# Sparse attention on one core: rotations moved off TensorE, gains folded into weights, another order of the projections

## The chip, the core and the metric

One core of a Trainium2 chip runs the whole program. The metric is the device time of one execution in microseconds (us). Engines are TensorE (PE), VectorE (DVE), ScalarE (ACT) and GpSimd (POOL); SyncE (SP) issues the weight transfers.

## The reference

Two transformer blocks on 512 tokens of width 1024, 16 heads of 64. What the change touches is the second layer of the first block, an attention with three branches over shared keys and values. Its core, cut:

```python
hn = rms_norm(h, kv_norm)
kv = (hn @ w_kv).reshape(b, s, 3, 2, NSA_KV_GROUPS, HEAD_DIM)
hid = jax.nn.gelu(jnp.einsum('bncgf,cfe->bncge', blk, cmp_w1))
cmp = jnp.einsum('bncge,ced->bncgd', hid, cmp_w2)
k_slc, v_slc = partial_rope(kv[:, :, 1, 0]), kv[:, :, 1, 1]
k_win, v_win = partial_rope(kv[:, :, 2, 0]), kv[:, :, 2, 1]
...
proj = h @ w_q
q = proj[..., :NSA_HEADS * DH].reshape(b, s, NSA_HEADS, DH)
gates = jax.nn.sigmoid((proj[..., NSA_HEADS * DH:] + gate_b).astype(jnp.float32)).reshape(b, s, 3, NSA_HEADS)
q_rot = partial_rope(q)
...
out = jnp.einsum('bsch,bschd->bshd', gates.astype(o.dtype), o).reshape(b, s, NSA_HEADS * DH)
return out @ w_o
```

`o` holds the compressed branch (31 compressed tokens, plain q), the selected branch (with 8 blocks of 64 keys and up to 16 chosen, all are) and the window branch (512 wide, so causal). `partial_rope` turns 16 of a head's 64 columns: x1 cos - x2 sin and x2 cos + x1 sin. `h` is normed with one gain for w_kv (`kv`) and another for w_q (`mix1`), from the same tensor.

## The kernel before

Activations are held turned (features on partitions, 8 tiles of 128) in `x_res`, the full rows of 512 tokens in the columns. Each projection is a sequence of blocks of weights, 1 MB each (`in_wstream`, 159 in all). SP loads a block into `w_raw`, in two buffers; ACT rounds it to `w_hi` (L508) and DVE takes the rest, `w_lo` (L513); `three` then makes each fp32 product of three (L527 to L529). The split of block n+1 starts on ACT when the products of block n-1 are done, and DVE follows. Besides that, each engine has a hand-written order of its own, and semaphores tie them.

A block of queries or keys is 2 tiles x 8 x 3 products of 128x512; of values (`tensor_block_N`) 96 products of 256 columns; a squeeze block (`tensor_compress`, the first product of the compression's MLP) 24 of 256; the gate 24 of 512. The order before: keys (4 blocks), two values blocks, four squeeze blocks, four blocks of queries, gate. Between the blocks stand pairs of rotations: TensorE multiplies the head's columns by a 128x128 matrix `rot1` (L1925, two fp32 products to a pair shown as x4 instructions), and DVE makes cosine product, sine product and sum (L1932, L1934, L1937). `scalar_resplit` and `vector_resplit` (L481, L486) write the input again, with the gain of `mix1`, behind the squeeze blocks.

The attention runs in units, 9 to each of 4 groups: one of compressed scores, then for two pairs of heads the units (half, branch). Step m issues on TensorE `scores(m)`, `values(m-4)`, `turn(m-3)` (transposes of the probabilities). ACT does exponentials (L1802), copies half of the turned ones (L1814), `cmpT` (L1811) and `o_hi` (L1820); DVE masks and takes the largest (L1853, it also moves the scores out of PSUM), copies the other half (L1878), inverses and `o_lo`; POOL scales (L1909). `scores(m+1)` waits until DVE has taken the largest of m (`n_mx`).

In the second block of the model the same kind of rotation is done with ACT copies (L1949), a cosine product on DVE (L1958) and a sine product and a sum on POOL (L1965, L1968).

## Time and profile before

| | |
|---|---|
| median of three runs | 2036.76 us (2034.79 to 2038.66) |
| profiled execution | 2036.7 us, span 2034.9 us, mean granted clock 0.989 |
| busy PE, DVE, ACT, POOL | 1969.0, 1373.1, 855.1, 243.6 us |
| values and rotations | from 648.96 us |
| squeeze blocks end, queries begin | 695.26 us |
| end of the gate block's products | 752.80 us |
| compressed scores begin | 758.03 us |
| scores of the attention's ninth step | 787.20 us |

Times inside the profile are counted from the start of the span. An engine's busy time does not say what limits the program; where PE is idle in a window, the row behind the gap says which event ended it. The granted clock is a mean; 1.00 is 2.4 GHz and 0.50 is 1.2 GHz.

### The profile page before, as it was taken

The numbers are of one execution on the slowest core, as the hardware profiler recorded it, in microseconds if no ns is written. First come the engines' busy times: TensorE is split into PE (matmuls) and PEld (weight loads), VectorE is DVE, ScalarE is ACT, GpSimd is POOL, SyncE is SP. The second block draws the span as 40 slices with busy tenths as digits, with TensorE's granted clock in tenths as the row PEclk, the third lists the DMA queues.
The fourth block names the chain that finished last, engine by engine and source line by source line (L and its number), as shares of the span: only waits on it lengthen the run. The fifth ranks groups of instructions, "written<-read, shape, count | busy, mean of one in ns | idle before, by whom it ended". The sixth has DMA issues, their size and how long they took to land.

```text
span 2034.9 us, 28447 instructions
## 1 busy us (share of the span) xinstructions
PE 1969.0 (97%) x11614; PEld 1665.9 (82%) x11614; DVE 1373.1 (67%) x1850; ACT 855.1 (42%) x1252; POOL 243.6 (12%) x315
## 2 busy tenths in 40 slices
PE   7999999999999899999999999998899999999998
PEld 6886789999888776778898998886688778999896
DVE  5347477677773787766877777778674358677774
ACT  3226453343442416654434333675652235343432
POOL 1010000000002115540000000073600300000001
PEclk9999999999999999999999999999999999999999
DMA  5220123323234340003232323231134122323231
GB/s 197 102 85 1 62 83 104 104 85 123 83 104 145 124 124 2 2 1 104 86 122 83 107 101 104 88 104 53 43 104 166 42 76 90 104 87 121 83 109 57
DMA packets 30012, 181.36 MB, mean 89 GB/s; under 512 B 4737, under 2 KB 5889, under 8 KB 9409
## 3 DMA queue, kind: packets, MB, share of 16 engines
q1 hardware_dynamic: 27072, 172.22, 24.9%
q0 software_dynamic: 1952, 6.03, 1.1%
q8 instruction: 90, 1.47, 0.3%
q10 hardware_dynamic: 864, 1.36, 0.2%
q14 instruction: 34, 0.27, 0.0%
HBM read 172.78 MB, written 2.10 MB: 86 GB/s over the span
## 4 chain that ended last, share of the span: by engine, by line
PE 89%; DVE 5%; ACT 2%; issue 2%; POOL 1%; DMA 0%; POOLq 0%; ACTq 0%; DVEq 0%
PE ps L527 26%; PE ps L528 26%; PE ps L529 26%; PE ps L1731 2%; PE ps L1767 2%; PE ps L1748 2%; PE ps L1084 1%; PE ps L1070 1%; DVE w_lo L513 1%; ACT leftT L1135 1%; DVE f_probs L1565 1%; PE ps L1233 1%; PE ps L1211 1%; DVE x_res L474 0%; PE ps L1925 0%
## 5 line engine op out<-in xcount | busy, mean ns | idle before, releaser
L527 PE MATMUL ps<-o_hi,w_hi 128*128 128x512 f32 x1024 | 401.4, 392 | 6.8 <-DVE o_lo L1315 2.5
L528 PE MATMUL ps<-o_lo,w_hi 128*128 128x512 f32 x1024 | 399.5, 390 | 0.0
L529 PE MATMUL ps<-o_hi,w_lo 128*128 128x512 f32 x1024 | 399.1, 390 | 0.0
L508 ACT ACTIVATE w_hi<-w_raw 128x2048 fp32r<-128x2048 f32 x120 | 229.6, 1913 | 370.6 <-PE ps L529 364.9
L527 PE MATMUL ps<-h_hi,w_hi 128*128 128x512 f32 (+1 forms) x960 | 345.3, 360 | 12.9 <-DVE h_lo L318 9.3
L528 PE MATMUL ps<-h_lo,w_hi 128*128 128x512 f32 (+1 forms) x960 | 342.2, 356 | 0.0
L529 PE MATMUL ps<-h_hi,w_lo 128*128 128x512 f32 (+1 forms) x960 | 342.1, 356 | 0.0
L513 DVE TENSOR_TENSOR w_lo<-w_raw,w_hi 128x2048 fp32r<-128x2048 f32 x120 | 278.5, 2321 | 71.8 <-ACT w_hi L508 71.6
L527 PEld LDWEIGHTS ps<-o_hi,w_hi 128*128 128x128 f32 x1024 | 192.7, 188 | 47.5 <-DVE o_lo L1315 3.3
L529 PEld LDWEIGHTS ps<-o_hi,w_lo 128*128 128x128 f32 x1024 | 192.7, 188 | 40.7
L528 PEld LDWEIGHTS ps<-o_lo,w_hi 128*128 128x128 f32 x1024 | 192.9, 188 | 38.3 <-issue 0.2
L527 PEld LDWEIGHTS ps<-h_hi,w_hi 128*128 128x128 f32 x960 | 182.4, 190 | 42.0 <-issue 12.4
L528 PEld LDWEIGHTS ps<-h_lo,w_hi 128*128 128x128 f32 x960 | 182.5, 190 | 27.8 <-issue 1.2
L529 PEld LDWEIGHTS ps<-h_hi,w_lo 128*128 128x128 f32 x960 | 182.4, 190 | 25.9
L842 ACT ACTIVATE w_hi<-w_raw 128x1024 fp32r<-128x1024 f32 x39 | 41.4, 1062 | 294.0 <-PE ps L529 294.0
L928 DVE TENSOR_TENSOR hid_buf<-ps,first_product 128x512 f32<-128x512 f32 x39 | 27.0, 692 | 191.8 <-PE ps L529 191.8
L527 PE MATMUL ps<-tok_hi,sum_hi 128*128 128x256 f32 x468 | 132.4, 283 | 0.0
L528 PE MATMUL ps<-tok_lo,sum_hi 128*128 128x256 f32 x468 | 132.4, 283 | 0.0
L529 PE MATMUL ps<-tok_hi,sum_lo 128*128 128x256 f32 x468 | 132.4, 283 | 0.0
L959 DVE TENSOR_TENSOR x_res<-ps,x_res 128x1024 f32<-128x1024 f32 x78 | 91.8, 1215 | 3.5 <-PE ps L529 3.5
L832 ACT ACTIVATE hid_buf<-hid_buf 128x1024 f32<-128x1024 f32 x48 | 50.9, 1060 | 93.9 <-DVE hid_buf L936 93.9
L527 PEld LDWEIGHTS ps<-tok_hi,sum_hi 128*128 128x128 f32 x468 | 89.9, 192 | 0.0
(350 smaller groups left out, 3448.4 us busy)
## 6 DMA issues: line engine op xcount, KB each, us to landing
w_raw<-in_wstream SPq DMA_DIRECT2D x159, 1024.0 KB, 4.9
x_res<-in_xT SPq DMA_DIRECT2D x4, 512.0 KB, 4.6
e_cmp<-kv_nat POOLq DMA_DIRECT2D x8, 128.0 KB, 6.7
k_slc<-kv_nat POOLq DMA_DIRECT2D x8, 128.0 KB, 2.7
k_win<-kv_nat POOLq DMA_DIRECT2D x8, 128.0 KB, 7.5
mem_in<-in_memT POOLq DMA_DIRECT2D x1, 1024.0 KB, 5.1
out_T<-x_res SPq DMA_DIRECT2D x4, 256.0 KB, 2.2
out_T<-x_res ACTq DMA_DIRECT2D x4, 256.0 KB, 2.8
```

The source lines that it names most:

```text
L508: act.activation(w_hi[:, par, :, :], w_raw[:, par, :, :], ACT.Copy).then_inc(hi_ready, 1)
L513: dve.tensor_tensor(w_lo[:, par, :, :], w_raw[:, par, :, :], f32(w_hi[:, par, :, :]), ALU.subtract).then_inc(split_ready, 1)
L527: pe.matmul(o, l_hi, r_hi, start=first, stop=False)
L528: pe.matmul(o, l_hi, r_lo, start=False, stop=False)
L529: return pe.matmul(o, l_lo, r_hi, start=False, stop=last)
L832: act.activation(hid_buf[:, :, :], hid_buf[:, :, :], ACT.Square).then_inc(hid_y, 1)
L842: act.activation(w_hi[:, par, 4:8, :], w_raw[:, par, 4:8, :], ACT.Copy).then_inc(plain_high, 1)
L928: dve.tensor_tensor(q[:, 0:2, :], two(low), twice(first_product[:, :]), ALU.add).then_inc(product_added, 1)
L959: dve.tensor_tensor(x[:, t:t + 2, :], ps[:, bank:bank + 2, :], x[:, t:t + 2, :], ALU.add).then_inc(tile_free, 1)
L1731: mm = pe.matmul(ps[:, 2 * i + e, 0:w], q_rot[r, p, P * t:P * t + P], n_keys[br][r, g, 0:w], start=True, stop=True)
L1748: mm = pe.transpose(flat[:, c:c + P], n_probs[:, n % 4, e, at:at + P], ident[:, :])
L1767: mm = pe.matmul(ps[rows(e), 7, P * t:P * t + P], n_values[br][:, j, HD * g:HD * g + HD], n_probsT[:, n % 2, e, P * m:P * m + P], start=False,
```

## The change

1. Twenty products of a zero tile (`warm`) stand ahead of the first block.
2. The norm of `kv` writes its output without gain, once; the gains of `kv` and `mix1` are multiplied into the weights of eleven blocks (`GAINED`) as they are split, in 8 parts of 256 columns, 4 of 512 for the values, 8 of 64 for the gate. TensorE may begin a block when half its parts are ready. The re-split of x goes.
3. The 15 blocks stand in a new order: keys, V0, C00, V1, C01, gate, Q0, C10, Q1, C11, Q2, Q3 (V values, C squeeze, Q queries). The two values blocks are products of 512 columns, accumulated over both blocks. The gate has 64 output rows; its sigmoid is computed while Q0 and Q1 run.
4. Rotations are done by four ACT copies with a sign, a DVE product and POOL product and sum. Two of the twelve turn each pair of key tiles (0 to 3), two the tiles of Q0 (4, 5), all within the projections; six stand at steps 5, 8, 11, 14, 17 and 20 of the attention (`TURN_AT`). The columns of each head are permuted in the weights to suit.
5. The first group of the attention begins with two key units, and its compressed unit is third. `scores(0)` lies between the two tiles of Q3 in other banks (`n_early` holds its probabilities). The compressed contribution to the values comes at the third unit of a pair.

```diff
-STAGES = [("sb_qkv", 12), ("sb_o", 4), ("mlp0", 32), ("kv", 6), ("cmp", 4), ("q", 4), ("gate", 1), ("nsa_o", 4),
+STAGES = [("sb_qkv", 12), ("sb_o", 4), ("mlp0", 32), ("kv", 15), ("nsa_o", 4),
...
+KEYS = FIRST["kv"]
+VALUES = (KEYS + 4, KEYS + 6)
+SQUEEZE = ((KEYS + 5, KEYS + 7), (KEYS + 10, KEYS + 12))
+GATE = KEYS + 8
+QUERIES = (KEYS + 9, KEYS + 11, KEYS + 13, KEYS + 14)
+GAINED = [KEYS, KEYS + 1, KEYS + 2, KEYS + 3, VALUES[0], VALUES[1], GATE, *QUERIES]
...
+            kv=norm(b["kv"] - 4, [x_split(None)], [(x, S, None, acc)], "TN"),
...
+        def tensor_idle(pe, rows, n):
+
+            for _ in range(n):
+                pe.matmul(ps[:, IDLE_BANK, :], rows[:, 0:P], rows, start=True, stop=True)
...
-        def scalar_resplit(act):
...
-        def vector_resplit(dve):
...
+        def gained_parts(blk):
+
+            g = g_of("kv" if blk < GATE else "mix1")
+            if blk in VALUES:
+                k0 = 4 * VALUES.index(blk)
+                return [(S * k, S, g[:, k0 + k:k0 + k + 1]) for k in range(4)]
+            return [(BLK * k, HD if blk == GATE else BLK, g[:, k:k + 1]) for k in range(KT)]
...
+            if is_gained(blk):
+                parts = gained_parts(blk)
+                for i, (at, n, g) in enumerate(parts):
+                    ins = act.activation(of_block(w_hi, par, at, n), of_block(w_raw, par, at, n), ACT.Copy, scale=g)
+                    if i == len(parts) // 2 - 1:
+                        ins.then_inc(part_high, 1)
+                ins.then_inc(hi_ready, 1)
+                return
...
+            if is_gained(blk):
+                parts = gained_parts(blk)
+                dve.wait_ge(part_high, GAINED.index(blk) + 1)
+                for i, (at, n, g) in enumerate(parts):
+                    if i == len(parts) // 2:
+                        dve.wait_ge(hi_ready, blk + 1)
+                    ins = dve.scalar_tensor_tensor(out=of_block(w_lo, par, at, n), in0=of_block(w_raw, par, at, n), scalar=g,
+                                                   in1=f32(of_block(w_hi, par, at, n)), op0=ALU.mult, op1=ALU.subtract)
+                    if i == len(parts) // 2 - 1:
+                        ins.then_inc(part_ready, 1)
+                ins.then_inc(split_ready, 1)
+                return
...
-            pe.wait_ge(split_ready, blk + 1)
+            if is_gained(blk):
+                pe.wait_ge(part_ready, GAINED.index(blk) + 1)
+            else:
+                pe.wait_ge(split_ready, blk + 1)
...
+                    if is_gained(blk) and j == 0 and k == KT // 2:
+                        pe.wait_ge(split_ready, blk + 1)
...
-            NSA.append((g, None, 0, 0))
-            NSA += [(g, 2 * g + i, half, br) for i in (0, 1) for half in (0, 1) for br in (0, 1)]
+            units = [(g, 2 * g + i, half, br) for i in (0, 1) for half in (0, 1) for br in (0, 1)]
+            units.insert(2 if g == 0 else 0, (g, None, 0, 0))
+            NSA += units
         NU = len(NSA)
-        CMP_AT = [9 * g for g in range(GROUPS)]
+        CMP_AT = [NSA.index((g, None, 0, 0)) for g in range(GROUPS)]
+        TURN_AT = {5: 2, 8: 3, 11: 4, 14: 5, 17: 6, 20: 7}
...
+                if half + br == 0:
+                    pe.wait_ge(t_turned, 5 + p)
...
+                if half + br == 2:
                     pe.wait_ge(n_c0, CMP_AT[g] + 1)
...
+            def first_scores(pe):
+                pe.wait_ge(dup_k, 256)
+                pe.wait_ge(g_ready, 1)
+                pe.wait_ge(cgel, 8)
+                scores(0)
...
+                if m in TURN_AT:
+                    scalar_turn(act, 4 + TURN_AT[m])
...
+                        inverse(m - 1)
+                    if m in TURN_AT:
...
+                if n in TURN_AT:
+                    pool_rotate(pool, 4 + TURN_AT[n])
...
-        def tensor_rope(pe, first, n):
-
-            for k in range(first, first + n):
-                rot, src, dst = ROPES[k]
-                wait(pe, rope_b, k - 1)
-                pe.matmul(ps[:, rope_bank(k), :], rot[:, :], src, start=True, stop=True).then_inc(rope_mm, 1)
...
-        def vector_rope(dve, first, n):
-
-            for k in range(first, first + n):
-                rot, src, dst = ROPES[k]
-                wait(dve, rope_ready, k)
-                dve.tensor_tensor(rope_t[:, 0, :], src, cosT[:, :], ALU.mult).then_inc(rope_a, 1)
-                dve.wait_ge(rope_mm, k + 1)
-                dve.tensor_tensor(rope_t[:, 1, :], ps[:, rope_bank(k), :], sinT[:, :], ALU.mult).then_inc(rope_b, 1)
-                dve.wait_ge(rope_a, k + 1)
-                dve.wait_ge(rope_b, k + 1)
-                dve.tensor_tensor(dst, rope_t[:, 0, :], rope_t[:, 1, :], ALU.add).then_inc(rope_ready, 1)
...
+        def scalar_turn(act, r):
+
+            act.wait_ge(tile_free, 4 + turned_at(r) + 1)
+            wait(act, t_turned, r - 1)
+            src, dst = turned_rows(r)
+            for to, at, sign in HALVES:
+                ins = act.activation(swap_of(r)[to:to + 32, :], src[at:at + 32, :], ACT.Copy, scale=sign)
+            ins.then_inc(t_swapped, 1)
+
+        def vector_turn(dve, r):
+
+            dve.wait_ge(t_swapped, r + 1)
+            src, dst = turned_rows(r)
+            dve.tensor_tensor(dst, src, cosT[:, :], ALU.mult).then_inc(t_cosines, 1)
+
+        def pool_rotate(pool, r):
+
+            src, dst = turned_rows(r)
+            pool.wait_ge(t_swapped, r + 1)
+            pool.tensor_tensor(swap_of(r), swap_of(r), sinT[:, :], ALU.mult).then_inc(t_sines, 1)
+            pool.wait_ge(t_sines, r + 1)
+            pool.wait_ge(t_cosines, r + 1)
+            pool.tensor_tensor(dst, dst, swap_of(r), ALU.add).then_inc(t_turned, 1)
...
+        def tensor_gate_block(pe):
+
+            par = GATE % 2
+            pe.wait_ge(part_ready, GAINED.index(GATE) + 1)
+            pe.wait_ge(tile_free, 2 * GATE + 1)
+            for k in range(KT):
+                if k == KT // 2:
+                    pe.wait_ge(split_ready, GATE + 1)
+                mm = three(pe, ps[0:HD, 2 * par, :], w_hi[:, par, k, 0:HD], w_lo[:, par, k, 0:HD], h_hi[:, k, :], h_lo[:, k, :],
+                           k == 0, k == KT - 1)
+            mm.then_inc(tile_done, 2)
...
+            tensor_idle(pe, warm[:, :], 20)
...
-            tensor_block_N(pe, b["kv"] + 4, b["kv"] % 2, WHOLE)
-            pe.wait_ge(tile_free, 4 + 2 * (b["kv"] + 4))
-            tensor_rope(pe, 0, 2)
-            tensor_block_N(pe, b["kv"] + 5, (b["kv"] + 1) % 2, WHOLE)
-            tensor_rope(pe, 2, 2)
-            tensor_compress(pe)
-
-            def turn_queries(pair, then=None):
-                def run(pe):
-                    pe.wait_ge(tile_free, 4 + 2 * (b["q"] + pair + 1))
-                    tensor_rope(pe, 4 + 2 * pair, 2)
-                    if then is not None:
-                        then(pe)
-                return run
-            tensor_linear_T(pe, b["q"], 4, h_hi, h_lo, ready=(r_ready, 0, 1), between={
-                1: turn_queries(0), 2: turn_queries(1, tensor_turn_hidden), 3: turn_queries(2, tensor_compressed)})
-            gate, par = b["gate"], b["gate"] % 2
-            tensor_block_T(pe, gate, par, h_hi, h_lo, S, tiles=(0,))
-            turn_queries(3)(pe)
-            pe.wait_ge(tile_free, 4 + 2 * gate + 1)
-            for t in range(QT):
-                mm = pe.transpose(ps[:, 2 * par + 1, P * t:P * t + P], gates_T[:, P * t:P * t + P], ident[:, :])
-            mm.then_inc(tile_done, 1)
-            pe.wait_ge(rope_ready, 6)
-            pe.wait_ge(dup_k, 256)
-            pe.wait_ge(ccmp_done, 3)
+            query = lambda q, inner=None: tensor_block_T(pe, QUERIES[q], QUERIES[q] % 2, h_hi, h_lo, S, inner=inner)
+            tensor_wide(pe, VALUES[0], 0, h_hi, h_lo, (0, 1, 6, 7))
+            tensor_compress(pe, 0, 0)
+            tensor_wide(pe, VALUES[1], 1, h_hi, h_lo, (0, 1, 6, 7))
+            tensor_compress(pe, 0, 1)
+            tensor_gate_block(pe)
+            query(0)
+            tensor_gates(pe)
+            tensor_compress(pe, 1, 0)
+            query(1)
+            tensor_compress(pe, 1, 1)
+            query(2)
+            tensor_turn_hidden(pe)
+            first_scores, sparse_rest, last = tensor_nsa(pe)
+            query(3, first_scores)
```

Three places in the engines' own orders (line numbers are those of each version's file; the products L527 to L529 and L1731 of before are L569 to L571 and L1796 of the changed kernel). The first is TensorE between the last block of queries and gate and the attention. Before:

```order
L527 MATMUL ps<-h_hi,w_hi 128x512
L528 MATMUL ps<-h_lo,w_hi 128x512
L529 MATMUL ps<-h_hi,w_lo 128x512
L1925 MATMUL ps<-q_plain,rot_72 128x512 [waits rope_b,tile_free]
L1925 MATMUL ps<-q_plain,rot_72 128x512 [waits rope_b]
L2283 MATMUL ps<-ident,gates_T 128x128 [waits tile_free]
L2283 MATMUL ps<-ident,gates_T 128x128 x3
L1722 MATMUL ps<-k_cmp,q_plain 128x64 [waits c_done,tile_free,dup_k,rope_ready]
L1722 MATMUL ps<-k_cmp,q_plain 128x64 x7
L1731 MATMUL ps<-k_slc,q_rot 128x512 [waits n_mx]
```

Now, from the first tile's end of Q3, and then from its second tile's end:

```order
L571 MATMUL ps<-h_hi,w_lo 128x512
L1796 MATMUL ps<-k_slc,q_rot 128x512 [waits c_gel,t_turned,g_ready,dup_k]
L1796 MATMUL ps<-k_slc,q_rot 128x512
L1796 MATMUL ps<-k_slc,q_rot 128x128 x2
L569 MATMUL ps<-h_hi,w_hi 128x512 [waits tile_free]
```

```order
L571 MATMUL ps<-h_hi,w_lo 128x512
L2096 MATMUL ps<-cact,w2c 64x124 [waits n_mx,c_gel]
L2096 MATMUL ps<-cact,w2c 64x124 x3
L2100 MATMUL ps<-w2c,cval 128x64 x8
L1796 MATMUL ps<-k_win,q_rot 128x512 [waits n_mx,tile_free]
L1796 MATMUL ps<-k_win,q_rot 128x512
L1796 MATMUL ps<-k_win,q_rot 128x128 [waits n_mx]
L1796 MATMUL ps<-k_win,q_rot 128x128
L1785 MATMUL ps<-k_cmp,q_plain 128x64 [waits c_done,n_mx]
L1785 MATMUL ps<-k_cmp,q_plain 128x64 x7
```

The rotations and the gate's transposes are gone from there, the first key scores stand ahead of the second tile, the compressed tokens' products follow it, and the compressed scores come third. The second place is DVE at step 11 of the attention, from the copy of step 11 to the maximum of step 12. Before:

```order
L1878 COPY n_probsT<-ps 128x768 [waits n_pv,n_t]
L1870 RECIPROCAL n_rcp<-n_sum 128x4 [waits n_p]
L1853 ISA n_probs,n_min<-ps,m_causal 128x384 [waits n_s,n_t]
L1853 ISA n_min 128x1
L1853 ISA n_probs,n_min<-ps,m_causal 128x384
```

Now:

```order
L1954 COPY n_probsT<-ps 128x768 [waits n_pv,n_t]
L1946 RECIPROCAL n_rcp<-n_sum 128x4 [waits n_p]
L2030 TENSOR_TENSOR q_rot<-q_plain,cosT 128x512 [waits t_swapped]
L1929 ISA n_probs,n_min<-ps,m_causal 128x384 [waits n_s,n_t]
L1929 ISA n_min 128x1
L1929 ISA n_probs,n_min<-ps,m_causal 128x384
```

The cosine product, with its wait for ACT's copies, stands ahead of the next maximum. The third place is ACT at the same step. Before:

```order
L1814 ACTIVATE n_probsT<-ps 128x512 [waits n_pv,n_t]
L1802 ACTIVATE n_probs,n_sum<-n_probs,n_min 128x512 [waits n_mx]
L1802 ACTIVATE n_probs,n_sum<-n_probs,n_min 128x512
L1802 ACTIVATE n_probs,n_sum<-n_probs,n_min 128x128 x2
L1820 ACTIVATE o_hi<-ps 128x512 [waits n_pv]
L1811 ACTIVATE cmpT<-ps 128x512 [waits n_t]
```

Now:

```order
L1888 ACTIVATE n_probsT<-ps 128x512 [waits n_pv,n_t]
L2023 ACTIVATE turned_far<-q_plain 32x512 [waits t_turned,tile_free]
L2023 ACTIVATE turned_far<-q_plain 32x512 x3
L1875 ACTIVATE n_probs,n_sum<-n_probs,n_min 128x512 [waits n_mx]
L1875 ACTIVATE n_probs,n_sum<-n_probs,n_min 128x512
L1875 ACTIVATE n_probs,n_sum<-n_probs,n_min 128x128 x2
L1894 ACTIVATE o_hi<-ps 128x512 [waits n_pv]
L1885 ACTIVATE cmpT<-ps 128x512 [waits t_turned,n_t]
```

Four copies stand between ACT's copy of the turned probabilities and its next exponentials.

## Rows read from the trace of the kernel before

**Rows 1.** The page: chain that ended last, shares by engine.

```profile
PE 89%; DVE 5%; ACT 2%; issue 2%; POOL 1%; DMA 0%; POOLq 0%; ACTq 0%; DVEq 0%
```

**Rows 2.** Windows: length, busy us (instructions) of PE, PEld, DVE, ACT, POOL, clock, DMA share, GB/s.

```profile
648.96:676.00 27.04, 27.04 (x206) 25.11 (x205) 16.83 (x15) 8.56 (x5) 10.21 (x10) 1.00 0.22 78
676.00:695.26 19.26, 13.10 (x93) 12.28 (x92) 11.77 (x9) 11.83 (x13) 0.00 (x0) 0.91 0.59 192
695.26:752.80 57.54, 57.53 (x257) 45.58 (x258) 45.20 (x58) 10.87 (x7) 8.15 (x16) 1.00 0.41 122
752.80:758.03 5.23, 2.12 (x9) 0.91 (x7) 4.95 (x9) 0.00 (x0) 0.00 (x0) 1.00 0.41 174
758.03:787.20 29.17, 26.34 (x181) 17.58 (x181) 20.16 (x74) 16.54 (x54) 12.91 (x21) 0.77 0.00 1
787.20:893.00 105.80, 105.80 (x1025) 77.69 (x1024) 81.83 (x276) 74.44 (x236) 61.36 (x101) 1.00 0.01 2
```

**Rows 3.** Chain that ended last, first block: start us, us, what.

```profile
14.32 0.42 PE ps L529
```

**Rows 4.** Timeline of DVE, block 1's split: start us, us, engine line op.

```profile
19.11 2.29 DVE L513 TENSOR_TENSOR w_lo<-w_raw,w_hi 128x2048 fp32r<-128x2048 f32 x1
```

**Rows 5.** Timeline of PE in the squeeze blocks; brackets: idle time before, releaser.

```profile
679.44 0.35 PE L527 MATMUL ps<-w_hi,o_hi 128*124 128x256 f32 x1 [1.03 <-issue]
...
682.85 0.35 PE L527 MATMUL ps<-w_hi,o_hi 128*124 128x256 f32 x1 [0.34 <-issue]
```

**Rows 6.** Chain that ended last, 648 to 745 us.

```profile
648.66 0.23 PE ps L528
...
649.23 0.12 PE ps L528
...
685.90 3.46 issue
...
691.37 0.21 PE ps L527
...
695.26 0.47 PE ps L527
...
729.94 1.72 PE ps L1925 x4
```

**Rows 7.** Timelines of ACT and DVE: re-splits, and swaps of the second block.

```profile
689.75 5.00 ACT L481 ACTIVATE h_hi<-x_res,gain 128x512 fp32r<-128x512 f32 x8
694.38 5.38 DVE L486 SCALAR_TENSOR_TENSOR h_lo<-x_res,gain,h_hi 128x512 fp32r<-128x512 f32 x8
1308.24 5.13 ACT L1949 ACTIVATE swapped<-inp 32x512 f32<-32x512 f32 x8 [2.40 <-DVE inp L696]
```

**Rows 8.** Timelines of POOL and DVE: additions, and rotations of the second block.

```profile
663.57 9.42 POOL L2027 TENSOR_TENSOR b_raw<-e_cmp,cpos 128x248 f32<-128x248 f32 x8 [13.82 <-DVE o_lo L2050]
1343.40 1.28 POOL L1965 TENSOR_TENSOR swapped<-swapped,sinT 128x512 f32<-128x512 f32 x1
1357.75 3.58 DVE L1958 TENSOR_TENSOR inp<-inp,cosT 128x512 f32<-128x512 f32 x3
1362.56 3.23 POOL L1968 TENSOR_TENSOR inp<-inp,swapped 128x512 f32<-128x512 f32 x1
```

**Rows 9.** Chain that ended last, the second key unit's scores.

```profile
765.40 2.10 PE ps L1731 x4
```

**Rows 10.** Timelines of ACT, DVE and PE at step 11 and behind it.

```profile
804.31 0.71 ACT L1802 ACTIVATE n_probs<-n_probs,n_min 128x512 f32<-128x512 f32 x1
804.78 0.56 DVE L1853 CUSTOM_DVE_ANT_0 n_probs<-ps,m_causal 128x384 f32<-128x384 f32 x1
809.54 0.95 DVE L1878 COPY n_probsT<-ps 128x768 f32<-128x768 f32 x1
810.62 1.07 PE L1762 MATMUL ps<-cmpT,v_cmp 32*64 32x512 f32 x4
814.21 0.96 DVE L1878 COPY n_probsT<-ps 128x768 f32<-128x768 f32 x1 [1.86 <-PE ps L1748]
```

More of the change, by code:

```diff
@@ L1788, in third @@
                 turn(NU - 1)
-            return {1: second, 4: third, 7: lambda: values(NU - 1)}
+            return first_scores, rest, {1: second, 4: third, 7: lambda: values(NU - 1)}
         def scalar_nsa(act):
@@ L1927, in vector_rope @@
[L1927 to L1937 removed]
+                else:
+                    scale(n)
@@ L2333, in _, with behind @@
             scalar_mlp(act, 0, "mlp0", "kv")
-            scalar_linear(act, b["kv"], 6, root="kv", between={4: scalar_rows(0), 5: scalar_rows(1)})
-            scalar_compress(act)
-            scalar_linear(act, b["q"], 4, between={1: scalar_gelu})
-            scalar_gates(act)
+            scalar_linear(act, KEYS, 4, root="kv")
+            def behind(blk, *then):
+                next_split(act, "scalar", blk, 0, 0)
+                for f in then:
+                    f(act)
+            turn = lambda r: lambda act: scalar_turn(act, r)
+            behind(VALUES[0], scalar_rows(0), turn(0), turn(1))
+            behind(SQUEEZE[0][0])
+            behind(VALUES[1], scalar_rows(1), turn(2), turn(3))
+            behind(SQUEEZE[0][1])
+            behind(GATE)
+            behind(QUERIES[0])
+            behind(SQUEEZE[1][0])
+            behind(QUERIES[1], scalar_gates, turn(4), turn(5))
+            behind(SQUEEZE[1][1])
+            behind(QUERIES[2], scalar_gelu)
+            behind(QUERIES[3])
             scalar_nsa(act)
@@ new lines, in queries @@
+            def queries(q, tiles=(0, 1)):
+                for j in tiles:
+                    dve.wait_ge(tile_done, 2 * QUERIES[q] + j + 1)
+                    to_T(dve, q_plain)(0, q, j, 2 * (QUERIES[q] % 2) + j).then_inc(tile_free, 1)
+            split = lambda blk: next_split(dve, "vector", blk, 0, 0)
+            split(VALUES[0])
+            freed(VALUES[0])
+            vector_rows(0)(dve)
+            vector_turn(dve, 0)
+            vector_turn(dve, 1)
+            split(SQUEEZE[0][0])
@@ new lines, in _ @@
+            vector_squeezed(dve, 0)
+            split(GATE)
+            dve.wait_ge(tile_done, 2 * GATE + 2)
+            dve.tensor_tensor(gates_T[:, :], ps[0:HD, 2 * (GATE % 2), :], rstd[0:HD, :], ALU.mult).then_inc(tile_free, 2)
+            split(QUERIES[0])
+            queries(0)
+            split(SQUEEZE[1][0])
+            freed(SQUEEZE[1][0])
+            vector_gates(dve)
+            split(QUERIES[1])
+            vector_gates_inverse(dve)
+            vector_turn(dve, 4)
+            vector_turn(dve, 5)
@@ L2423, in _ @@
+            queries(1)
+            split(SQUEEZE[1][1])
+            vector_squeezed(dve, 1)
+            vector_gelu_argument(dve)
+            split(QUERIES[2])
+            vector_gelu(dve)
+            queries(2)
+            largest_first, sparse_rest = vector_nsa(dve)
+            split(QUERIES[3])
+            vector_turned(dve)
+            queries(3, (0,))
+            largest_first()
+            queries(3, (1,))
+            vector_compressed(dve)
+            sparse_rest()
             vector_residual(dve, "mlp1")
@@ L2546, in layout @@
     kv = weight_blocks(i["nsa_w_kv"])
-    blocks += [kv[0], kv[1], kv[2], kv[4], kv[3], kv[5]]
-    for c in range(2):
-        blocks += weight_blocks(i["cmp_w1"][c][:D]) + weight_blocks(i["cmp_w1"][c][D:])
+    keys = lambda n: weight_blocks(head_order(i["nsa_w_kv"][:, BLK * n:BLK * n + BLK]))[0]
+    values = wide_blocks(np.concatenate([i["nsa_w_kv"][:, BLK * n:BLK * n + BLK] for n in (3, 5)], axis=1))
+    squeeze = [weight_blocks(i["cmp_w1"][c][D * half:D * half + D])[0] for c in range(2) for half in range(2)]
     wq = i["nsa_w_q"][0]
-    blocks += weight_blocks(wq[:, :D])
-    blocks += weight_blocks(np.concatenate([wq[:, D:], np.zeros((D, BLK - 48), wq.dtype)], axis=1))
+    queries = weight_blocks(head_order(np.ascontiguousarray(wq[:, :D])))
+    gate = weight_blocks(np.concatenate([wq[:, D:], np.zeros((D, BLK - 48), wq.dtype)], axis=1))[0]
+    blocks += [kv[0], kv[1], keys(2), keys(4), values[0], squeeze[0], values[1], squeeze[1], gate, queries[0], squeeze[2],
+               queries[1], squeeze[3], queries[2], queries[3]]
     blocks += weight_blocks(i["nsa_w_o"][0]) + mlp_blocks(i["mlp_w1"][1], i["mlp_w2"][1])
```

285 lines of the change are left out of this document (147 added, 138 removed).

## Prediction

> **What bounds the kernel now.** I read the chain that ended last first: TensorE holds 89% of it [rows 1], so a change is worth what it takes out of TensorE's own work or out of its waits. Then I cut the changed stretch into windows [rows 2]. The reader is to compare the length of each window with the busy time of PE in it. From the first values block (648.96) to the ninth step of the sparse attention (787.20) are 138.24 us, and three windows hold idle time or half clock: the squeeze products (19.26 us with 13.10 busy), the end of the gate (5.23 with 2.12) and the filling of the attention's pipeline (29.17 us at a granted clock of 0.77). From 787.20 to 893.00 PE is busy 105.80 of 105.80 us: the attention's steady state is bound by TensorE, DVE is busy 81.83 of it and ACT 74.44. Last I looked at single rows for prices.
>
> **The sum from 648.96 to 787.20.** TensorE's prices at full clock: a product of 512 columns follows the next by 0.23 us, one of 256 by 0.12, and at half clock 0.43 [rows 3] and 0.21 [rows 6]. The work of before adds up to 94.9 us: values 2 x 96 x 0.12 = 23.0, squeeze 96 x 0.119 = 11.4, queries 4 x 48 x 0.227 = 43.5, gate 24 x 0.227 = 5.4, five pairs of rotations at 1.72 = 8.6 [rows 6], turned and compressed tokens about 2.9. The rest of the 138.24 are waits.
>
> 1. *The rotations leave TensorE.* Minus 8.6 (the sixth pair lies inside the gate's end and is counted there). The norm's gain, folded into the weights, and the ACT copies and GpSimd sums of the first six rotations cost TensorE nothing as long as ACT, DVE and GpSimd have room beside the blocks: between 695.26 and 752.80 DVE is busy 45.2 of 57.5 us, ACT 10.9, GpSimd 8.2 [rows 2]. DVE loses three operations per rotation and gets one. Without that cover each block's split would be late by what it runs over.
>
> 2. *Wide values.* 96 products of 512 for 192 of 256: 96 x 0.227 = 21.8 for 23.0, minus 1.3. The first scores (two products of 512, two of 128, 1.28 us a step) now lie inside Q3: plus 1.3. Together nothing.
>
> 3. *Squeeze blocks between long blocks.* Before they stand in a row, each 2.85 us long, shorter than the split through ACT and DVE, whose second half alone is 2.29 [rows 4], and than its transfer. The waits are 1.03, 0.34 and 3.46 us [rows 5, 6], then 16 products at 0.21 for 0.12 after the long one (1.5), and 1.5 us until the re-split of x lets TensorE go on at 695.26 (0.2 of it a product that starts slowly) [rows 6]: 7.9 in all. The re-split itself is 8 ACT and 8 DVE operations of 5.0 and 5.4 us [rows 7] and is gone. Now a block of 10.9 us lies beside each squeeze block, so minus 7.9. New waits come in their place. The split of the gate block stands on ACT behind the swaps of rotations 2 and 3, and these behind GpSimd's sums: I put the start of its second additions at 655.5 (a split and the rows' low part, three operations of about 2.2 us behind 648.96) and their end at 665 (9.42 us when DVE works beside it [rows 8]). Two rotations of 2.6 us and the last swap of 2.56 follow, and the values end near 673.6. I take 2.0 us, bounds 0 and 4 (GpSimd's operations 1.28 us each, or 1.28 and 3.23 [rows 8]). A gained block is split in eight parts; after four of them TensorE may begin. A part of 512 columns costs 0.625 us on ACT and 0.67 on DVE [rows 7]; one of 256 lies between half of that and the whole. I take 0.40 and 0.41, so 4 x 0.81 = 3.25 us until half is ready (2.6 to 5.2), against a squeeze block of 2.85: 0.4 before Q2, bounds 0 and 2.3. The turn of the hidden tokens waits for a gelu that now begins later: 1.1, bounds 0 and 2. Plus 3.5. Of about 1.0 us of small starts I keep 0.6: minus 0.4.
>
> 4. *The gate's end.* The window 752.80 to 758.03 vanishes: its rotations and sigmoid lie under Q0 and Q1. Minus 5.2.
>
> 5. *The filling.* Before, the compressed scores come first and TensorE waits for their maximum, and then the first key scores wait for theirs: the second key unit starts at 765.40, 7.4 us behind 758.03 [rows 9]. Now scores(0) stand between the two tiles of Q3 and their maximum is taken under its second tile, and the compressed step is the third. Both waits drop out: minus 7.4. Bounds 4 (one of them comes back, as the compressed step still has a chain through DVE) and 10 (the half clock goes too; the 0.77 in [rows 2] is the price of the idle time before it).
>
> Sum without the rotations inside the attention: -8.6 - 7.9 + 3.5 - 0.4 - 5.2 - 7.4 = -26.0.
>
> **The six rotations inside the attention.** Each puts four copies (5.13 / 8 = 0.64 each, 2.56 us [rows 7]) on ACT ahead of the exponentials of its step, and on DVE a product that waits for them, ahead of the next maximum. What is queued behind it is the maximum, for which TensorE's next scores wait. An operation of that size costs DVE 0.67 us [rows 7]; where GpSimd works beside it three such products take 3.58 us, 1.19 each [rows 8]. I take 0.95. On a plain step DVE idles 1.86 us before its copy of the turned probabilities, which takes 0.96 [rows 10], 1.1 with the small inverse behind it. From the same moment ACT's own copy and the swap take 0.6 + 2.56. DVE is thus held for 2.06 and busy for 0.95 longer, 3.0 in all, against 1.86 of slack: 1.1 us for steps 8 and 17. At step 11 there is no slack, as its successor carries o_hi and the copy of the compressed probabilities: the swap would run from 804.31 to 806.87 and DVE's product to 807.8, while DVE began its maximum at 804.78 and its copy at 809.54, and TensorE began the values at 810.62 without a wait [rows 10]. ACT's o_hi slips by 2.56, DVE's copy ends at 813.0, and TensorE waits 2.4. Step 20 is the same. For step 14 I take the middle, 1.75; for step 5, in the filling, the whole 3.0. Sum 3.0 + 1.1 + 2.4 + 1.75 + 1.1 + 2.4 = 11.75. Bounds: nothing, if the idle time of DVE and ACT (24 and 31 us of the 105.80 [rows 2]) takes it all, and 8.0 a rotation, if TensorE waits for the whole chain. I take the value in between, since each figure of it stands in a row. GpSimd's part, 2.6 to 5 us, lies beside; the rotated queries are wanted five steps later or more.
>
> At this point a rule bears on the matter. The profile shows a GpSimd operation on 128x512 at 1.28 us alone and at 3.23 beside DVE, and DVE's product at 1.19 [rows 8] where an operation of its size takes 0.67 [rows 7]. The Trainium skill, page "SBUF — State Buffer", section "Who interferes with whom", says that a VectorE instruction with two SBUF inputs contends with a GpSimd instruction that reads SBUF and that the later one blocks for the whole of the other. The stretched rows agree with that in direction. By the rule in its full form DVE's cosine product, released by the same event as GpSimd's sine product, would wait for all of it each time.
>
> **The start.** The first twelve products run at half clock, 0.43 instead of 0.23 us [rows 3], 2.4 us. Twenty idle products ahead of them may take that away, but block 1 then waits for w_lo, which ends at 21.4 (19.11 + 2.29 [rows 4]). The twelfth product ended at 14.74, 36 more of 0.227 put the block's end at 22.9, and it would be 20.5. Gain 1.5, bounds 0 and 2.4.
>
> Total: -26.0 - 1.5 + 11.75 = -15.75. The profiled execution took 2036.7 us, as good as the median of 2036.76, so the forecast is 2021.0.
>
> **The rivals.**
> *A. As worked out: 2021.0*, own range 2015 to 2026. Chance 0.50.
> *B. The rotations in the attention are free.* The slack of ACT and DVE swallows them, TensorE stays full: 2036.7 - 27.5 = 2009.2. For it speaks their idle time, against it that the DVE product stands straight ahead of a maximum that TensorE waits for. 0.17. With the new waits of 3.5 gone as well: 2005.7, 0.04.
> *C. GpSimd and DVE stretch each other.* The gate 2.0 later than I took, and each rotation 1.0 us more (GpSimd's sine product of 1.28 waited out, not 0.28 of it): +8.0, 2029.0, and up to 2032 with a spell of half clock after a longer stall (16 products at 0.21 followed the 3.46 us, 1.5 us [rows 5, 6]). 0.22. The rule of the Trainium skill named above, in its full form, leads to this time.
> *D. Slower.* One mechanism: TensorE waits at each of the six rotations for the whole chain of swap, cosine, sine and sum, 2.56 + 0.95 + 1.28 + 3.23 = 8.0 us, because the scores of a pair want q_rot at once: 6 x 8.0 = 48, 2036.7 - 27.5 + 48 = 2057. It decides from 27.5 / 6 = 4.6 us a rotation, and is slower by over 0.2% from 5.3. Against it: a pair's rotation is issued five steps or more ahead of its first scores. 0.03.
> *E. No change,* within 4 us: stalls of 4 to 5 us at each rotation, 0.04.
>
> **How the numbers follow.** 0.2% is 4 us, about what a measurement of this kernel can tell from no change. Faster: A, B and C, 0.93; same: E, 0.04; slower: D, 0.03. The range from 2008 to 2030 holds A, the first form of B and most of C; D, E, the deep form of B and C's far end, together about 0.18, lie outside. A alone has 2015 to 2026.
>
> **What the profile of the changed kernel would show.** Step 1: no rotation products between the blocks, and blocks of queries back to back. Step 3: squeeze blocks with waits of under 0.5 us; a wait before the gate block of 2 us, released by a split that stood behind GpSimd. Step 4: no idle time between the last projection and the attention but the compressed products. Step 5: the compressed step third and without idle time before the second key unit. Rotations: TensorE's row before the scores or values behind steps 8, 11, 14, 17 and 20 shows 1.1, 2.4, 1.75, 1.1 and 2.4 us of idle time, put down to DVE. Start: first products at 0.23, the second block at 21.4. The prediction is wrong if these stalls are absent (B) or above 3 us (C, D), if the clock falls behind one of them, or if a split of a gained block comes too late at each of the eleven blocks.

## The result: 2029.2 us, and the profile after

| | before | changed |
|---|---|---|
| median | 2036.33 us (8 runs, 2034.63 to 2038.66) | 2029.20 us (8 runs, 2028.12 to 2030.62) |
| ratio | | 0.9966, interval 0.9957 to 0.9975 |
| profiled span | 2034.9 us | 2026.4 us |

Faster by 7.1 us, clear of the 4 us that I held for measurable. That lies inside the range 2008 to 2030, but near its end, and it is less than half of the 15.75 us that I worked out. One correction to the text on the change: the compressed contribution comes at a pair's fourth unit (half 1, branch 1), not the third.

The chain that ended last in the changed kernel, from its page, shares by engine:

```profile
PE 85%; DVE 7%; ACT 3%; issue 3%; POOL 1%; DMA 0%; POOLq 0%; ACTq 0%; DVEq 0%
```

TensorE's share was 89% [rows 1]: the chain now runs through other engines more often, though TensorE does less. Windows of the changed kernel, columns as in [rows 2]; cut at the start of the values, the start of their second block's products, the gate's start, the end of Q3, the scores of the ninth step, and the output projection's last wait:

```profile
647.75:662.43 14.68, 13.87 (x74) 11.78 (x72) 9.90 (x8) 12.11 (x15) 10.31 (x13) 1.00 0.21 71
662.43:678.79 16.36, 14.31 (x73) 11.84 (x73) 16.36 (x13) 10.24 (x19) 15.14 (x9) 1.00 0.37 129
678.79:739.05 60.26, 58.36 (x282) 46.19 (x284) 40.38 (x74) 28.27 (x54) 14.21 (x20) 1.00 0.57 175
739.05:768.66 29.61, 24.42 (x195) 17.98 (x194) 18.86 (x68) 16.52 (x49) 13.03 (x22) 0.88 0.01 1
768.66:902.88 134.22, 124.08 (x1174) 90.60 (x1174) 90.84 (x290) 95.00 (x272) 83.50 (x123) 1.00 0.01 1
```

The kernel before, cut at the end of the gate block's products, the scores of the ninth step and the same wait:

```profile
752.80:787.27 34.47, 28.53 (x190) 18.56 (x188) 25.11 (x82) 16.54 (x54) 12.91 (x21) 0.80 0.07 28
787.27:911.21 123.94, 121.77 (x1170) 90.06 (x1170) 87.44 (x285) 81.26 (x252) 67.24 (x111) 1.00 0.01 2
```

| stretch | before | changed | measured | forecast |
|---|---|---|---|---|
| start to the values | 648.96 | 647.75 | -1.2 | -1.5 |
| projections, to the last one's end | 103.84 | 91.30 | -12.5 | -15.9 |
| to the scores of the ninth step | 34.47 | 29.61 | -4.9 | -7.1 |
| to the output projection | 123.94 | 134.22 | +10.3 | +8.75 |

The ninth step is cut where the chain passes from the transposes to its scores, 0.07 us behind their start in the timeline (787.20 and 768.59). The profiles are single executions: in versions that do not differ ahead of the values, the first values product starts anywhere from 646.1 to 649.5 us. So below I compare stretches inside a trace, and not their positions.
The forecasts are the prediction's terms sorted by stretch: -8.6 - 7.9 + 3.5 - 0.4, less 2.5 for the compressed tokens' products, which moved behind Q3; then -5.2 - 7.4 + 2.5 + 3.0; then 11.75 less the 3.0 of step 5. The attention's steady state is no longer full: from the ninth step to the output projection TensorE lacks work for 10.1 us (124.1 busy of 134.2), where it lacked 2.2 before (121.8 of 123.9).

### The profile page after: what moved, and what is told of

The parts are those of the page before. It is cut to its first block, busy times and chain, and to the rows that moved or that the text cites. A ratio compares the mean times of both kernels' runs of the same rounds, so it can differ in the third digit from the quotient of the medians.

```text
span 2026.4 us, 28429 instructions
## 1 busy us (share of the span) xinstructions
PE 1960.4 (97%) x11514; PEld 1655.9 (82%) x11514; DVE 1367.9 (68%) x1886; ACT 894.2 (44%) x1361; POOL 278.6 (14%) x339
## 4 chain that ended last, share of the span: by engine, by line
PE 85%; DVE 7%; ACT 3%; issue 3%; POOL 1%; DMA 0%; POOLq 0%; ACTq 0%; DVEq 0%
PE ps L569 25%; PE ps L570 25%; PE ps L571 25%; PE ps L1833 2%; PE ps L1813 2%; PE ps L1796 2%; DVE w_lo L555 1%; PE ps L1137 1%; PE ps L1123 1%; DVE w_lo L548 1%; ACT turned_far L2023 1%; DVE f_probs L1618 1%; ACT leftT L1188 1%; PE ps L1286 1%; PE ps L1264 1%
## 5 line engine op out<-in xcount | busy, mean ns | idle before, releaser
L569 PE MATMUL ps<-o_hi,w_hi 128*128 128x512 f32 x1024 | 401.3, 392 | 6.8 <-DVE o_lo L1368 2.5
L571 PE MATMUL ps<-o_hi,w_lo 128*128 128x512 f32 x1024 | 399.0, 390 | 0.0
L569 PE MATMUL ps<-h_hi,w_hi 128*128 128x512 f32 (+1 forms) x960 | 344.1, 358 | 6.0 <-DVE w_lo L555 3.3
L538 ACT ACTIVATE w_hi<-w_raw 128x2048 fp32r<-128x2048 f32 x109 | 208.6, 1914 | 309.8 <-PE ps L571 303.5
L571 PE MATMUL ps<-h_hi,w_lo 128*128 128x512 f32 (+1 forms) x960 | 341.3, 356 | 0.0
L555 DVE TENSOR_TENSOR w_lo<-w_raw,w_hi 128x2048 fp32r<-128x2048 f32 x109 | 254.3, 2333 | 65.5 <-ACT w_hi L538 65.3
L569 PEld LDWEIGHTS ps<-o_hi,w_hi 128*128 128x128 f32 x1024 | 192.8, 188 | 47.8 <-DVE o_lo L1368 3.3
L571 PEld LDWEIGHTS ps<-o_hi,w_lo 128*128 128x128 f32 x1024 | 192.7, 188 | 40.5
L569 PEld LDWEIGHTS ps<-h_hi,w_hi 128*128 128x128 f32 x960 | 181.4, 189 | 36.2 <-DVE w_lo L555 4.1
L571 PEld LDWEIGHTS ps<-h_hi,w_lo 128*128 128x128 f32 x960 | 181.4, 189 | 26.1
L569 PE MATMUL ps<-tok_hi,sum_hi 128*128 128x256 f32 x468 | 132.4, 283 | 0.0
L571 PE MATMUL ps<-tok_hi,sum_lo 128*128 128x256 f32 x468 | 132.4, 283 | 0.0
L569 PEld LDWEIGHTS ps<-tok_hi,sum_hi 128*128 128x128 f32 x468 | 89.9, 192 | 0.0
## 6 DMA issues: line engine op xcount, KB each, us to landing
k_win<-kv_nat POOLq DMA_DIRECT2D x8, 128.0 KB, 10.3
```

The lines of the kernel that those rows point to most:

```text
L538: act.activation(w_hi[:, par, :, :], w_raw[:, par, :, :], ACT.Copy).then_inc(hi_ready, 1)
L555: dve.tensor_tensor(w_lo[:, par, :, :], w_raw[:, par, :, :], f32(w_hi[:, par, :, :]), ALU.subtract).then_inc(split_ready, 1)
L569: pe.matmul(o, l_hi, r_hi, start=first, stop=False)
L571: return pe.matmul(o, l_lo, r_hi, start=False, stop=last)
```

## The experiments

"Less" and "more" are against the changed kernel's 2029.20 us. The kernel before was measured beside each version, with medians from 2035.88 to 2036.50; the changed kernel was not, so up to about 0.5 us of a difference can be the chip's.

**The rotations left out of the attention.**

```diff
-        TURN_AT = {5: 2, 8: 3, 11: 4, 14: 5, 17: 6, 20: 7}
+        TURN_AT = {}
...
+                queries_of = q_rot if p < 2 else q_plain
```

> The six rotations inside the attention are left out (their ACT copies, DVE product and GpSimd work; the scores of those six tiles read the unturned queries), TensorE's own work is unchanged. Theory H (the rotations hold DVE and with it TensorE): in the changed kernel's trace the ninth step to the output projection takes 134.2 us against 123.9 before, and one more stall of 2.7 us lies at step 5; so 2029.2 falls by 10 to 13, to 2016 to 2019. Rival O (the new order of the units itself costs the attention its time): a fall of at most 5, to 2024 or more, with waits of TensorE left at the same steps.

Measured 2016.29 us (2015.94 to 2016.84): 12.9 less. Theory H holds. The waits of TensorE at the steps of the rotations, in the changed kernel (timeline of PE; the fourth row is a wait at the output projection):

```profile
764.73 0.59 PE L1796 MATMUL ps<-k_slc,q_rot 64*128 64x384 f32 x2 [2.69 <-DVE n_min L1929]
778.27 1.35 PE L1796 MATMUL ps<-k_slc,q_rot 64*128 64x512 f32 x8 [0.62 <-DVE pcmp L1917]
780.58 1.31 PE L1833 MATMUL ps<-n_probsT,v_kv 128*64 128x128 f32 x20 [0.96 <-DVE n_probsT L1954]
804.26 1.35 PE L1796 MATMUL ps<-k_slc,q_rot 64*128 64x384 f32 x8 [1.60 <-DVE n_min L1929]
...
902.88 0.50 PE L569 MATMUL ps<-o_hi,w_hi 128*128 128x512 f32 x1 [1.42 <-DVE o_lo L1961]
```

Without the rotations all but the last are gone. The eighth step's scores and the output projection's last wait, there:

```profile
760.74 1.35 PE L1799 MATMUL ps<-k_slc,q_rot 64*128 64x384 f32 x8
...
890.51 0.50 PE L569 MATMUL ps<-o_hi,w_hi 128*128 128x512 f32 x1 [1.42 <-DVE o_lo L1964]
```

From the eighth step to that wait are 129.8 us here and 138.15 in the changed kernel (764.73 to 902.88): five rotations cost 8.4, for which I had 8.75.

**Whole rotations in ACT's slack.**

```diff
+        TURN_AT = {3: 2, 10: 3, 11: 4, 19: 5, 20: 6, 28: 7}
...
+                if m in TURN_AT:
+                    scalar_turn(act, 4 + TURN_AT[m])
                 if 3 <= m < NU + 3:
                     copy(m - 3)
```

and on DVE the product of step m stands behind `largest(m + 1)`.

> The same rotations, moved: at steps 3, 10, 11, 19, 20 and 28, where ACT has only the small exponentials of a compressed unit (idle 2.5 us in the trace), with ACT's four copies ahead of its copy of the step and the DVE product one maximum later, ahead of the copy of that step. Theory H: the price of a rotation is where it stands, nearly all of it comes back, 9 to 12 us, so 2017 to 2020. Rival P (GpSimd's and DVE's contention is the price, wherever the rotation stands): a fall of under 4, so 2025 to 2029.

Measured 2021.41 (2019.44 to 2021.79), 7.8 less: most of the 12.9 comes back with all the work still done, a little less than expected. TensorE now waits for ACT (timeline of PE):

```profile
754.11 1.31 PE L1833 MATMUL ps<-n_probsT,v_kv 128*64 128x128 f32 x20 [1.43 <-ACT n_probsT L1888]
...
785.48 1.07 PE L1830 MATMUL ps<-cmpT,v_cmp 32*64 32x512 f32 x4 [1.16 <-ACT n_probsT L1888]
```

The first wait stands behind the single swap of step 3. The second, and one of 1.15 at 821.56, stand behind two whole swaps in consecutive steps, which are more than ACT's idle time there.

**Rotations spread, copy by copy.**

```diff
+        SWAP_STEPS = {2: (3, 3, 4, 5), 3: (7, 8, 10, 10), 4: (11, 11, 14, 15), 5: (16, 17, 19, 19), 6: (20, 20, 23, 24), 7: (25, 26, 28, 28)}
```

> The four ACT copies of each rotation are spread, one to a plain step and two where ACT has only a compressed unit's exponentials, ahead of the copy of the step, and the DVE product one maximum later. Theory H (what counts is the hold of 2.56 us on ACT and DVE at one place): 1.5 to 4 us less than with whole swaps in the slack steps (2021.4), so 2017.5 to 2020, near the 2016.3 without any rotation in the attention. Rival P (GpSimd and DVE contend wherever it stands): no better than 2021.

Measured 2019.15 (2016.60 to 2022.25), 10.0 less. The only waits of over 0.3 us that are left in the steps up to 855 are in the filling and this one (timeline of PE):

```profile
764.99 1.31 PE L1835 MATMUL ps<-n_probsT,v_kv 128*64 128x128 f32 x20 [0.64 <-DVE n_probsT L1956]
```

The times of this version and of the one with whole swaps overlap, so the medians alone do not rank them. The traces do, for the stretch from the ninth step's scores to the output projection's last wait: 129.5 us with whole swaps (766.46 to 895.97), 127.0 spread (767.48 to 894.49), 125.9 without rotations (764.60 to 890.51).

**GpSimd's second additions left out.**

```diff
+                        if c == 1:
+                            pool.engine_nop().then_inc(b_added, 1)
+                            continue
```

> The second eight additions on GpSimd (positions onto the compressed values' rows) are left out, so nothing runs beside DVE's split of the second values block. Theory S (GpSimd stretches that split: four parts of 1.35 us instead of 0.69, and TensorE waits 1.0 and 1.9 us for them): the parts fall to 0.7 us and the two waits to under 0.5 together, the gate's wait goes too, total minus 2.5 to 3.5, so 2026 to 2027. Rival (the split of a values block starts too late by itself behind a squeeze block of 2.85 us): the waits stay above 1.5 us together and the time within 1 us of 2029.

Measured 2026.24 (2023.81 to 2028.93), 3.0 less. What I had not foreseen is the wait at the second values block. Timelines of PE, DVE and POOL there, changed kernel:

```profile
654.85 6.97 POOL L2126 TENSOR_TENSOR b_raw<-e_cmp,cpos 128x248 f32<-128x248 f32 x8 [4.37 <-DVE o_lo L2153]
660.27 5.48 DVE L548 SCALAR_TENSOR_TENSOR w_lo<-w_raw,gain,w_hi 128x512 fp32r<-128x512 f32 x4 [1.60 <-ACT w_hi L533]
661.79 1.74 POOL L2036 TENSOR_TENSOR turned_near<-turned_near,sinT 128x512 f32<-128x512 f32 x1
662.43 0.50 PE L569 MATMUL ps<-w_hi,h_hi 128*128 128x512 f32 x1 [0.81 <-DVE w_lo L548]
663.60 1.59 POOL L2039 TENSOR_TENSOR kv_nat<-kv_nat,turned_near 128x512 f32<-128x512 f32 x1
665.15 1.74 POOL L2036 TENSOR_TENSOR turned_near<-turned_near,sinT 128x512 f32<-128x512 f32 x1
665.80 0.50 PE L569 MATMUL ps<-w_hi,h_hi 128*128 128x512 f32 x1 [1.72 <-DVE w_lo L548]
```

and without the additions (DVE, PE):

```profile
658.61 2.87 DVE L548 SCALAR_TENSOR_TENSOR w_lo<-w_raw,gain,w_hi 128x512 fp32r<-128x512 f32 x4 [2.20 <-ACT w_hi L533]
660.21 0.50 PE L569 MATMUL ps<-w_hi,h_hi 128*128 128x512 f32 x1 [0.25 <-DVE w_lo L548]
```

The same four parts take 5.48 us beside GpSimd and 2.87 without it; the second of TensorE's waits is gone. Only the last of the additions lies beside the split. From 661.79 on it is the products and sums of rotations 0 and 1, which the additions ahead of them in GpSimd's order push onto it; without the additions they are over 0.3 us into the split. The medians of this version spread over 5 us, but the traces agree: from the first values product to the gate's first are 31.0 us in the changed kernel (31.4 in seven other versions that leave this stretch as it is) and 28.0 here.

**The additions moved.** GpSimd's sums of rotations 0 to 3 first, then the additions; ACT's and DVE's split of the rows behind the gate's block.

```diff
+                if c == 1:
+                    for r in range(4):
+                        pool_rotate(pool, r)
                 wait(pool, b_split, c)
```

> GpSimd's second eight additions stand behind the sums of rotations 0 to 3, past the split of the second values block, and the rows' split moves behind the gate. Theory S: the two waits at the second values block go (2.9 us together) as they did with the additions left out, minus 2 to 3.5, so 2026 to 2027.5. Rival: the additions stretch the gate's or Q0's split instead and TensorE waits there: within 1 us of 2029.

Measured 2026.41 (2026.15 to 2027.61), 2.8 less with all the work done: it is the place of the additions that costs, not their work. The rival happened too, on a smaller scale: the gate's split beside them takes 4.35 us for 2.70, and TensorE waits 0.98 for the gate instead of 0.32, so that the stretch to the gate is 29.1 us.

**The first scores behind Q3.**

```diff
-            query(3, first_scores)
+            query(3)
+            first_scores(pe)
```

> The first scores stand behind the last block of queries instead of between its two tiles. If the early scores are worth what I put on them (the wait for the first maximum, 3.5 us less the overlap), the time rises by 2 to 4, to 2031 to 2033. If the filling is bound by the compressed unit's chain and by the half clock, as the trace of the changed kernel suggests, it rises by under 1.5.

Measured 2033.21 (2029.43 to 2034.71), 4.0 more in the medians, though its profiled span, from the fastest of its executions, was only 1.2 longer. The ten executions fall into two groups: three with a granted clock of 0.991 or 0.992 over the span took 2029.4 to 2030.8, seven with 0.989 or 0.990 took 2033.1 to 2034.7. So where the clock held, the early scores are worth 0.2 to 1.6 us, near the second reading's 1.5 at most, and the larger part of the median's 4.0 goes with the clock. Where in those executions it fell no trace shows.

**The old filling: compressed unit first as well.**

```diff
-            units.insert(2 if g == 0 else 0, (g, None, 0, 0))
+            units.insert(0, (g, None, 0, 0))
...
+            tensor_compressed(pe)
+            first_scores(pe)
```

> The changed kernel with the old filling: first scores behind Q3 and the compressed unit first. My prediction put this part at 7.4 us. Theory F (the filling was mis-sized: in the changed kernel the compressed unit's waits of 1.6 and 0.85 us and half clock remain, Q3's end to the ninth step's scores takes 29.6 us against 29.2 plus 2.5 for the compressed tokens' products, plus a stall of 2.7 us): the part is worth 3 to 5.5 us, so 2032 to 2034.5. If my number was right: 2036 or more. If nothing: within 1.5 of 2029.

Measured 2031.79 (2029.41 to 2034.15), 2.6 more, under the 3 to 5.5 of theory F and far from my 7.4. Undoing both parts costs less in the median than undoing one (4.0 above), with a spread of almost 5 us in each, so these medians bound the whole but do not price its parts. Timelines of PE in the filling; with the compressed unit first:

```profile
747.96 2.50 PE L1796 MATMUL ps<-k_slc,q_rot 64*128 64x512 f32 x8 [0.97 <-DVE pcmp L1917]
751.44 2.50 PE L1796 MATMUL ps<-k_win,q_rot 64*128 64x512 f32 x8 [0.97 <-DVE n_min L1929]
754.93 2.51 PE L1796 MATMUL ps<-k_slc,q_rot 64*128 64x384 f32 x8 [0.99 <-DVE n_min L1929]
```

changed kernel:

```profile
741.49 1.35 PE L1796 MATMUL ps<-k_win,q_rot 64*128 64x512 f32 x8
744.46 2.19 PE L1785 MATMUL ps<-k_cmp,q_plain 128*128 128x64 f32 x16 [1.61 <-DVE n_min L1929]
747.50 2.50 PE L1796 MATMUL ps<-k_slc,q_rot 64*128 64x384 f32 x8 [0.85 <-DVE pcmp L1917]
```

The reordering takes out two waits of about 1 us, leaves 1.6 and 0.85, and in this execution the scores still run at half clock behind them (2.50 us for eight instructions that take 1.35 at full).

**The compressed unit fourth**, its tokens' products behind the second unit's scores.

```diff
-            units.insert(2 if g == 0 else 0, (g, None, 0, 0))
+            units.insert(3 if g == 0 else 0, (g, None, 0, 0))
...
+                    if m == 1:
+                        behind_first(pe)
```

> The changed kernel with the compressed unit fourth in the first group and the compressed tokens' products behind the second unit's scores, nothing else. Theory F (the chain through DVE in the filling leaves TensorE idle and its clock falls; the version with all three edits shows the clock at 1.00 there and is about 3 us below the sum of the other two): minus 2 to 4, so 2025 to 2027. Rival (the gain in that version came from elsewhere): within 1 us of 2029.

Measured 2027.45 (2025.69 to 2031.60), 1.75 less, a little under what theory F asked. Its spread covers the changed kernel's median, so the gain is likely, not settled.

**The idle products**, taken out of the changed kernel, and alone in the kernel before.

```diff
-            tensor_idle(pe, warm[:, :], 20)
```

> The changed kernel without the twenty idle products. Theory W (they take away the half clock of the first twelve products, and the second block's split gives part of it back): the stages behind the start come 1.2 us later and the time rises by 1 to 1.5, to 2030.2 to 2030.7, which may not stand out. Rival: the clock falls at other places too, and the difference is over 3 us.

> The kernel before with the twenty idle products alone. Theory W: minus 1 to 1.5 us (the changed kernel's stages behind the start come 1.2 us earlier), 2034.6 to 2035.2. Rival: nothing that can be seen, as the second block's split takes it back.

Measured 2030.43 (2029.04 to 2032.58), 1.2 more, and 2035.74 (2034.78 to 2037.04) against 2036.50 for before on that chip, ratio 0.9996 with an interval of 0.9986 to 1.0005: a size of about 1 us fits both, though the second is under the 1 to 1.5 that I expected, and the times alone can't tell it from nothing. The traces can: the block that starts at 35.87 in the changed kernel starts at 37.05 without the idle products, and at 36.05 instead of 37.01 in the kernel before with them. The chain of the changed kernel shows why it is no more:

```profile
19.21 2.28 DVE w_lo L555
21.53 0.50 PE ps L569
...
33.61 2.21 DVE w_lo L555
35.87 0.58 PE ps L569
36.45 0.43 PE ps L570
```

The second block waits for its split as forecast, and the clock still falls after the idle time ahead of 35.87: nine slow products, most of them 0.43, where there were eight before.

**Spread rotations, late additions and compressed unit fourth together.** The edits of the three versions above.

> Spread rotations, late additions, and the compressed unit fourth in the first group with the compressed tokens' products behind the second unit's scores. By theories H and S together: 2029.2 - 11 - 3, so about 2015. If the filling was bound by the compressed unit's chain (waits of 1.6 and 0.85 us and half clock behind them), another 1 to 3 us: 2012 to 2014. If the filling only shifts its waits, 2015 to 2016.

Measured 2013.40 us (2012.08 to 2016.41), ratio to before 0.9893 (0.9876 to 0.9909): 15.8 below the changed kernel, 22.7 below the 2036.06 of the kernel before beside it. Its filling, a window and two rows of PE:

```profile
733.00:760.00 27.00, 23.76 (x199) 17.89 (x197) 17.02 (x60) 17.09 (x50) 11.12 (x18) 1.00 0.00 1
```

```profile
744.32 2.00 PE L1787 MATMUL ps<-k_cmp,q_plain 128*128 128x64 f32 x16 [1.57 <-DVE n_min L1933]
...
747.34 1.35 PE L1798 MATMUL ps<-k_win,q_rot 64*128 64x384 f32 x8
```

A wait of 1.57 is still there and the clock stays at 1.00 in that execution. In the version with the compressed unit fourth alone it fell behind the same wait:

```profile
749.21 3.56 PE L1785 MATMUL ps<-k_cmp,q_plain 128*128 128x64 f32 x16 [1.57 <-DVE n_min L1931]
```

That profile is of the slowest of its five executions (2031.60 us for a median of 2027.45). So the order alone does not always keep the clock up; what does is open.

## Why the prediction was wrong, step by step

*Rotations off TensorE, wide values, the gate's end:* as forecast. The rotation products are gone, TensorE's busy time in the projections falls from 97.67 to 86.54 us (2.5 of that are the compressed tokens' products, which moved behind Q3), and no window like the 5.23 us of [rows 2] is left.

*New waits in the projections, forecast 3.5:* this step failed in place and size. I looked for the late split at the gate, where TensorE waited 0.3 us, and never asked what GpSimd does to DVE while it splits the second values block. The waits there, 0.81 and 1.72 (1.6 and 1.7 in seven other versions with the same order), are worth 2.8 to 3.0 us by two experiments. With 1.0 before Q2 (forecast 0.4) and 0.7 at the hidden tokens (1.1), TensorE idles 4.8 us in the projections for my 3.5. The projections came out 3.4 us longer than forecast; the other 2.1 lie in TensorE's busy time. Products at the start and end of blocks follow each other later than by my prices, 2.0 us in all in the timeline, where I kept 0.6; the rest stays unassigned.

*The filling, forecast 7.4:* this step failed in kind. I took the whole stretch from 758.03 to 765.40 [rows 9] as waiting. It holds the compressed scores and the first key scores, which only move; the idle time in it was 1.84 us (waits of 0.85 and 0.99), beside 5.53 us of work at a granted clock of 0.55. The same slip stands ahead of the sum: the rest of the 138.24 us behind 94.9 of work is not waits, as the filling alone holds 26.34 us of work [rows 2]. From Q3's end to the ninth step are 29.6 us in the changed kernel and 33.8 with the old filling, 4.2 less, and 1.3 of that is work moved into Q3 (which I did count): net 2.9, where I had 6.1. The trace with the old filling is of the slowest of its ten executions, 2.4 us above their median; the medians give 2.6 for the whole part. The compressed unit's chain through DVE stayed, which I had named only as a bound.

*Work moved behind the eighth step:* not in the sum at all. Without any rotations the stretch from the eighth step's scores takes 129.8 us against 127.8 before (783.43 to 911.21). The first pair's compressed contribution (1.07 us of TensorE [rows 10]) now lies in it, and at the end of the attention a wait of 1.14 for DVE's copy stands where it was 0.30.

*The rotations in the attention, forecast 11.75:* right in mechanism, and near in sum. 12.9 by leaving them out, 11.9 between the two traces from the fourth step's scores (747.50 and 747.07) on; of these, 0.9 lies ahead of step 5's stall, where the same scores and transposes ran slower (2.50 us for 2.07), and 11.0 behind. DVE's product took 0.69 to 0.85 us for my 0.95. The single steps were not: I had 3.0, 1.1, 2.4, 1.75, 1.1, 2.4, and the idle times are 2.7, 1.6, 1.15, 1.6, 1.6, 1.2. Steps 11 and 20 had more slack than I gave them, steps 8 and 17 less, as the maximum behind them is the compressed unit's.

*Contention there (rival C):* its time, 2029.0, is the measured one by luck; neither its gate, 2.0 us later, nor its mechanism in the attention is what happened. Timelines of ACT, DVE and POOL at step 11, changed kernel:

```profile
787.56 2.54 ACT L2023 ACTIVATE turned_far<-q_plain 32x512 f32<-32x512 f32 x4
790.13 0.69 DVE L2030 TENSOR_TENSOR q_rot<-q_plain,cosT 128x512 f32<-128x512 f32 x1 [1.51 <-ACT turned_far L2023]
793.80 2.38 POOL L1984 TENSOR_SCALAR n_probs<-n_probs,n_rcp,gates 128x512 f32<-128x512 f32 x4 [2.24 <-DVE n_rcp L1946]
796.15 1.28 POOL L2036 TENSOR_TENSOR turned_far<-turned_far,sinT 128x512 f32<-128x512 f32 x1
797.51 1.28 POOL L2039 TENSOR_TENSOR q_rot<-q_rot,turned_far 128x512 f32<-128x512 f32 x1
```

In none of the attention's six rotations do the two products meet: GpSimd's queue holds its scaling of the step ahead of the sine product, which starts 6 us behind DVE's. I had read "released by the same event" without asking what stands ahead in GpSimd's order. In the projections they do meet, in the first rotation of Q0's tiles: DVE's product starts at 706.22 and takes 0.69 us, GpSimd's starts 0.05 later and takes 1.79 for 1.28, so there it is GpSimd that pays. In the second, DVE's product at 708.80 stands beside GpSimd's sum of the first (708.14, 1.30 us) and takes 1.19.

The contention that cost time was elsewhere, in the values' split, where DVE's parts took 1.37 us for 0.72. The Trainium skill's "SBUF — State Buffer", section "Who interferes with whom", has it that a DVE instruction with two SBUF inputs contends with a GpSimd instruction that reads SBUF. The trace agrees: `w_raw` and `w_hi`, and GpSimd's inputs, lie in SBUF. The section also has it that a DVE instruction with at most one SBUF input, outside the 2-port perf modes, does not contend with GpSimd, and the 1.28 us of GpSimd beside DVE's maxima, which read PSUM and a mask, agree.

*The start, forecast 1.5:* 1.0 to 1.2, by the wait for the second block's split that I gave. The clock's later fall, nine slow products for eight, was not in the sum.

*Slower (rival D) and the free rotations (rival B):* neither; the rotations were in between, at about 2 us each.
